# Pair weights and gate row multiplied in as an expert tile leaves PSUM, with two additions left in the combination, and a reordered routing stage

### What does this kernel compute?

```python
def moe(h, router_w, router_b, w_gate_up, w_down):
    hf = h.reshape(B * T, D)
    scores = jax.nn.sigmoid((hf @ router_w).astype(jnp.float32))
    ...
    _, idx = lax.top_k(jnp.where(in_group, sel, MASK_VALUE), TOP_K)
    w = jnp.take_along_axis(scores, idx, axis=-1)
    w = w / jnp.sum(w, axis=-1, keepdims=True)
    combine = jnp.sum(jax.nn.one_hot(idx, N_EXPERTS, dtype=jnp.float32) * w[..., None], axis=1)
    gu = jnp.einsum('nd,edf->nef', hf, w_gate_up)
    g, u = jnp.split(gu, 2, axis=-1)
    act = jax.nn.silu(g) * u * combine[..., None].astype(h.dtype)
    return jnp.einsum('nef,efd->nd', act, w_down).reshape(B, T, D)

def trunk_layer(x, cond, ...):
    ...
    x = x + g1 * (jnp.concatenate([o_a, o_g, o_w], axis=-1) @ w_out)
    h = rms_norm(x, norm2_g) * (1.0 + sc2) + sh2
    x = x + g2 * moe(h, router_w, router_b, w_gate_up, w_down)
```

### What does the change do?

The gate row and the pair weights are applied where an expert tile leaves PSUM. A second set of ten one-hot matmuls sorts the pair weights into slots (`wslot`); two VectorE operations per tile select the gate row of context or latent for each slot (`g2sel`), and the copy out of PSUM becomes one operation with two multiplications. The combination adds the two gathered rows and adds the sum to `x`. Beside it: the router's logits are made in four strips of 32 rows with the router's columns as weights, padded to 32 with zeros, evacuated by ScalarE, and summed by one more matmul; in the first layer the two matmuls that count ranks move ahead of two blocks of the next layer's modulation rows, and the token list ahead of two turns; the weights of expert tile 1 are loaded in the second block, after the first gather has landed. `expertsel` is `p % 32 == j` for 16 experts; `hot_token` and `hot_weight` are new places for one-hot tables, `lgT` one for the evacuated strips.

```diff
@@ -1458,7 +1465,8 @@
                         for cond in range(2):
                             sp.dma_start(lines[:, cond, :], gate_dram[2 * r + cond].partition_broadcast(P))\
                               .then_inc(s_lines, 16)
-                    sp.dma_start(rw, router_w.rearrange("(k p) n -> p k n", p=P)).then_inc(s_rw, 16)
+                    sp.wait_ge(s_rpad, 1)
+                    sp.dma_start(rw[:, :, 0:NE], router_w.rearrange("(k p) n -> p k n", p=P)).then_inc(s_rw, 16)
                     sp.dma_start(rc, route_consts).then_inc(s_rw, 16)
 
                     def store_rows(t):
@@ -1484,12 +1492,10 @@
                         load_win(sp, B_GATES, layer + 1)
                         load_win(sp, B_QI, layer + 1)
                         sp.wait_ge(s_mr, MOD1 * (layer + 2))
-                    sp.wait_ge(s_tab, 1)
-                    load_gate_up(sp, 1, 1, 1)
-                    load_down(sp, 1, 1, 1)
 
                 @block.gpsimd
                 def _(pool):
+                    pool.memset(rw, 0.0).then_inc(s_rpad, 1)
                     clear(pool, front_sems)
                     for t in range(NT):
                         pool.wait_ge(s_n2m, t + 1)
@@ -1529,14 +1535,22 @@
                                 last = pe.transpose(PS[:, 2 + b, col(k)], h2[:, t % 3, col(4 * b + k)], ident)
                             last.then_inc(s_n2t, 1)
 
-                    def logits(t):
+                    def logit_strips(t):
                         pe.wait_ge(s_n2c, 2 * t + 2)
                         if t == 0:
                             pe.wait_ge(s_rw, 2 * 16)
+                        if t >= 2:
+                            pe.wait_ge(s_lse, t - 1)
                         for k in range(KC):
-                            last = pe.matmul(PS[:, 6, t * NE:(t + 1) * NE], hTr[:, t % 2, k, :], rw[:, k, :],
-                                             start=(k == 0), stop=(k == KC - 1))
-                        last.then_inc(s_lg, 1)
+                            strip = slice(32 * (k % 4), 32 * (k % 4) + 32)
+                            last = pe.matmul(PS[strip, 7, col(t % 2)], rw[:, k, :], hTr[:, t % 2, k, :],
+                                             start=(k < 4), stop=(k >= 4), skip_group_check=True)
+                        last.then_inc(s_ls, 1)
+
+                    def logits(t):
+                        pe.wait_ge(s_lse, t + 1)
+                        pe.matmul(PS[:, 6, t * NE:(t + 1) * NE], lgT[:, t % 2, :], expertsel,
+                                  start=True, stop=True).then_inc(s_lg, 1)
 
                     pe.wait_ge(s_wo, 5 * 16)
                     turn_o(0)
@@ -1544,33 +1558,42 @@
                         if t + 1 < NT:
                             turn_o(t + 1)
                         project(t, 0)
+                        if t >= 2:
+                            logits(t - 2)
                         if t >= 1:
                             turn_h(t - 1)
                         project(t, 1)
                         if t >= 1:
-                            logits(t - 1)
+                            logit_strips(t - 1)
                     if layer + 1 < DEPTH:
                         next_mod_rows(pe, 0, 0)
                         next_mod_rows(pe, 1, 0)
+                    logits(NT - 2)
                     turn_h(NT - 1)
+                    logit_strips(NT - 1)
                     logits(NT - 1)
                     if layer + 1 < DEPTH:
                         mod_turn(pe, 0, 4, modrow_next, layer + 1)
-                        next_mod_rows(pe, 2, 0)
-                        mod_turn(pe, 1, 4, modrow_next, layer + 1)
-                        next_mod_rows(pe, 3, 0)
-
                     pe.wait_ge(s_cnt, 1)
                     pe.matmul(PS[:, 7, 0:nte], before, top2, start=True, stop=True)
                     pe.matmul(PS[:, 7, nte:2 * nte], all_ones, top2, start=True, stop=True).then_inc(s_rl, 1)
                     if layer + 1 < DEPTH:
+                        next_mod_rows(pe, 2, 0)
+                        mod_turn(pe, 1, 4, modrow_next, layer + 1)
+                        next_mod_rows(pe, 3, 0)
+                    pe.wait_ge(s_hot, 1)
+                    for n in range(2 * NT):
+                        last = pe.matmul(PS[:, 5, 0:NS], hot_place[:, n, :], hot_token[:, n, :],
+                                         start=(n == 0), stop=(n == 2 * NT - 1))
+                    last.then_inc(s_slt, 1)
+                    if layer + 1 < DEPTH:
                         mod_turn(pe, 2, 4, modrow_next, layer + 1)
                         mod_turn(pe, 3, 4, modrow_next, layer + 1)
-                    pe.wait_ge(s_hot, 1)
+                    pe.wait_ge(s_hotw, 1)
                     for n in range(2 * NT):
-                        last = pe.matmul(PS[:, 5, 0:NS], hot_place[:, n, :], hot_tile[:, n, :],
+                        last = pe.matmul(PS[:, 6, 0:NS], hot_place[:, n, :], hot_weight[:, n, :],
                                          start=(n == 0), stop=(n == 2 * NT - 1))
-                    last.then_inc(s_slt, 1)
+                    last.then_inc(s_slw, 1)
 
                 @block.scalar
                 def _(act):
@@ -1592,23 +1615,33 @@
                         for b in range(2):
                             act.wait_ge(s_n2t, 2 * t + b + 1)
                             if t >= 2:
-                                act.wait_ge(s_lg, t - 1)
+                                act.wait_ge(s_ls, t - 1)
                             act.activation(hTr[:, t % 2, 4 * b:4 * b + 4, :].rearrange("p k n -> p (k n)"),
                                            PS[:, 2 + b, :], ACT.Copy).then_inc(s_n2c, 1)
+
+                    def evac_strips(t):
+                        act.wait_ge(s_ls, t + 1)
+                        if t >= 2:
+                            act.wait_ge(s_lg, t - 1)
+                        act.activation(lgT[:, t % 2, :], PS[:, 7, col(t % 2)], ACT.Copy).then_inc(s_lse, 1)
 
                     evac_o(0)
                     for t in range(NT):
                         if t + 1 < NT:
                             evac_o(t + 1)
+                        if t >= 2:
+                            evac_strips(t - 2)
                         square(t, 0)
                         if t >= 1:
                             evac_h(t - 1)
                         square(t, 1)
                     act.activation(small[:, 0:1], minus_half[:, 0:1], ACT.Sigmoid)
+                    evac_strips(NT - 2)
                     if layer + 1 < DEPTH:
                         for n in range(2):
                             mod_rows_evac(act, n, 0, modrow_next, layer + 1)
                     evac_h(NT - 1)
+                    evac_strips(NT - 1)
                     act.wait_ge(s_lg, NT)
                     act.activation(sc, PS[:, 6, 0:nte], ACT.Sigmoid).then_inc(s_rg, 1)
                     if layer + 1 < DEPTH:
@@ -1724,8 +1757,9 @@
                     link(dve.tensor_tensor(hot_tile, tile_n.unsqueeze(2).to_broadcast(wide), tiles, ALU.is_equal))
                     tokens = rc[:, RC_TOKEN:RC_TOKEN + NT]
                     by_pair = hot_tile.rearrange("p (c t) j -> p c t j", c=2)
+                    token_pair = hot_token.rearrange("p (c t) j -> p c t j", c=2)
                     for cc in range(2):
-                        ins = dve.tensor_tensor(by_pair[:, cc], by_pair[:, cc],
+                        ins = dve.tensor_tensor(token_pair[:, cc], by_pair[:, cc],
                                                 tokens.unsqueeze(2).to_broadcast([P, NT, NS]), ALU.mult)
                     ins.then_inc(s_hot, 1)
 
@@ -1743,16 +1777,22 @@
                     dve.wait_ge(s_slt, 1)
                     dve.tensor_copy(slot_token[:, 0:NS], PS[:, 5, 0:NS])
                     dve.memset(slot_token[:, NS:NS + 1], 0).then_inc(s_tok, 1)
+                    for cc in range(2):
+                        link(dve.tensor_tensor(by_expert(tmp), by_expert(slots),
+                                               slot_f[:, cc, :].unsqueeze(2).to_broadcast([P, NT, NE]), ALU.is_equal))
+                        link(dve.tensor_tensor(tmp, tmp, tv, ALU.mult))
+                        link(dve.tensor_reduce(wpair[:, cc, :], by_expert(tmp), AX.X, ALU.add))
+                    dve.tensor_tensor(hot_weight, hot_tile, wpair.rearrange("p c t -> p (c t)").unsqueeze(2).to_broadcast(wide),
+                                      ALU.mult).then_inc(s_hotw, 1)
                     link(dve.tensor_reduce(looped_f, ef_used[:, 3:NS].rearrange("p (n two) -> p n two", two=2)[:, :, 0],
                                            AX.X, ALU.add))
                     link(dve.tensor_scalar(looped_f, looped_f, 2.0, None, ALU.mult))
                     dve.tensor_copy(tiles_looped, looped_f)
                     dve.tensor_copy(slot_i, slot_f)
-                    for cc in range(2):
-                        link(dve.tensor_tensor(by_expert(tmp), by_expert(slots),
```

(64 more changed lines are left out.)

### What does the profiler show before the change?

How to read it: one execution, slowest core, us unless ns; L and a number is a source line. 1 busy time by engine, 2 the same in 40 slices (tenths; PEclk the granted TensorE clock), 3 DMA queues, 4 the chain that set the end, 5 groups by cost and what they waited for, 6 DMA issues and landing times. The chain is left out here.

```text
span 1520.6 us, 18585 instructions
## 1 busy us (share of the span) xinstructions
PE 1295.4 (85%) x6622; PEld 783.4 (52%) x6623; DVE 577.1 (38%) x1246; ACT 358.0 (24%) x807; POOL 211.0 (14%) x195
## 2 busy tenths in 40 slices
PE   2999996899899679999649999779998955999980
PEld 1567744567745434544235776446774533544530
DVE  0212545677532501111161156267764341111116
ACT  3210002445411111111161000234552110111113
POOL 0000023530100000000120003064100001000004
PEclk9999998999999679999869999999999976999995
DMA  9700004439062769999443000344503214999935
GB/s 352 252 4 4 1 4 166 171 112 322 13 249 83 290 217 342 374 363 372 154 160 110 2 2 4 111 170 161 122 2 133 83 56 176 329 366 367 371 123 213
DMA packets 114568, 262.62 MB, mean 173 GB/s; under 512 B 10280, under 2 KB 19008, under 8 KB 114496
## 3 DMA queue, kind: packets, MB, share of 16 engines
q1 hardware_dynamic: 100816, 211.84, 40.1%
q0 software_dynamic: 8064, 29.36, 5.1%
q10 hardware_dynamic: 5616, 20.45, 3.3%
HBM read 230.38 MB, written 34.41 MB: 174 GB/s over the span
## 5 line engine op out<-in xcount | busy, mean ns | idle before, releaser
L1846 PE MATMUL PS<-W,T 128*128 128x512 f32 x544 | 244.0, 602 | 4.5 <-ACT T L1899 4.5
L1846 PEld LDWEIGHTS PS<-W,T 128*128 128x128 f32 x544 | 104.8, 193 | 136.7 <-issue 131.0
L663 PE MATMUL PS<-W,hT 128*128 128x384 f32 x320 | 129.8, 487 | 0.0
L1864 PE MATMUL PS<-W,T 128*128 128x512 f32 x272 | 126.4, 609 | 1.4 <-ACT T L1923 1.4
L1964 DVE TENSOR_TENSOR T<-PS,T 128x256 f32<-128x256 f32 x34 | 14.5, 426 | 242.9 <-ACT T L1910 242.9
L1516 PE MATMUL PS<-W 128*128 128x512 f32 x240 | 106.5, 593 | 0.0
L630 PE MATMUL PS<-hT,W 128*128 128x512 f32 x192 | 99.5, 600 | 0.0
L1443 POOL DMA_INDIRECT T<-h_rows,T x36 | 34.1, 949 | 393.4 <-PE PS L1836 331.3
L1960 DVE COPY T<-PS 128x1024 f32<-128x1024 f32 x34 | 41.7, 1226 | 120.1 <-PE PS L1864 120.1
L1910 ACT ACTIVATE T<-PS 128x256 f32<-128x256 f32 x34 | 13.1, 386 | 312.9 <-PE PS L1846 312.9
L666 PEld LDWEIGHTS PS<-W,hT 128*128 128x128 f32 x320 | 60.8, 190 | 42.3
(11 more groups left out here) (277 smaller groups left out, 1921.1 us busy)
## 6 DMA issues: line engine op xcount, KB each, us to landing
W<-in_w_gate_up SPq DMA_DIRECT2D x34, 2048.0 KB, 12.4
W<-in_mod_w SPq DMA_DIRECT2D x19, 2048.0 KB, 8.1
W<-in_w_down SPq DMA_DIRECT2D x34, 1024.0 KB, 10.7
y_rows<-T ACTq DMA_DIRECT2D x34, 512.0 KB, 8.6
W<-in_w_in SPq DMA_DIRECT2D x8, 2048.0 KB, 16.1
T<-gate_lines SPq DMA_DIRECT2D x16, 512.0 KB, 8.1
y_rows<-cst SPq DMA_DIRECT2D x1, 7680.0 KB, 33.5
T<-in_mod_w SPq DMA_DIRECT2D x3, 2048.0 KB, 13.6
```

Source lines behind the costliest of these rows:

```text
L663: pe.matmul(out[:, 0:QW].rearrange("p (j v d) -> p j v d", v=KVH, j=G), lhsT, w[:, 0:QW].rearrange("p (v j d) -> p j v d", v=KVH, j=G), st ...
L1846: last = pe.matmul(PS[:, 2 + par, :], hgT[:, par, k, :], w[:, k, :], start=(k == 0), stop=(k == KC - 1))
L1864: last = pe.matmul(PS[:, 6 + b, :], haT[:, par, col(f)], w[:, f, col(b, 512)], start=(f == 0), stop=(f == 1))
```

### What were the times without the change?

| what | value |
|---|---|
| median of 3 runs | 1524.95 us |
| the profiled execution: its own time, and its span | 1522.45 us, 1520.6 us |
| mean granted TensorE clock over the span | 0.936 |
| TensorE matmul busy | 85% |
| VectorE, ScalarE, GpSimd busy | 38%, 24%, 14% |
| first layer: last projection matmuls to first expert tile | 494 to 541 us |
| first layer: expert tiles, then combination and norm | 541 to 750 us, 754 to 790 us |
| second layer: the same three stretches | 1230 to 1273 us, 1273 to 1481 us, 1484 to 1517 us |

### What happened to the run time?

Faster: a run takes 2.3% less time than it did.

The kernel with the change takes 1491.66 us (median of 4 runs, 1490.41 to 1493.04), beside 1526.07 us for the kernel before on the same chip (1523.95 to 1528.46): a ratio of 0.9774, 95% interval 0.9756 to 0.9793, so 34.4 us less. The profiled execution took 1491.03 us, its span is 1489.2 us and its mean granted clock 0.94.

What follows compares the result with a forecast made beforehand. TensorE was taken to bound the kernel in the expert tiles, with the gain around them: logits 11, routing and gather 12, combination 12, together 35 us less, so 1490 us, between 1479 and 1502 us.

Steps and rivals of the forecast that it cites:

- The expert tiles keep their pace: Expert tiles: two added VectorE operations, at most some 2.5 us per tile, fit its waiting; the 34 tiles lose nothing.
- The fear that tile 1 would wait for its later weights: Expert tile 1, weights loaded after the gather: a possible smaller loss of a few us per layer.
- Logits, 11 us: Router logits between projections: strip matmuls save 1 us for each of ten tiles, and 1 more in the second layer's tail.
- 1 us saved for each of ten tiles: Router logits: estimated saving per tile after the extra matmul, from 16 narrow matmuls taking 1.85 us between projections.
- Routing and gather, 12 us: Routing block: about 5 us from moved rank matmuls, some 4 us at the first layer's gather, 3 at the second's.
- Moving the rank matmuls ahead of the modulation rows: First layer's routing: rank matmuls ran at 515.7 with input ready at 508.9; moving them gives about 5 us.
- the new limit: Before the first expert tile: with loads behind the gather, second one-hot matmuls (4.5 us) and the block's end become the limit.
- 7 us forecast: First gather to first expert tile, weights loaded behind it: some 4 us gained in the first layer, 3 in the second.
- Combination, 12 us: Combination: a 1.16 us weighting and a 1.24 us gating operation per tile leave the chain; 12 us in two layers.
- 1 to 2 us were taken off for late gathers: Combination: deduction from the 7.4 us gain of five tiles, where the gathers are late.

### Why was the prediction right, and where its terms were not?

The forecast was 35 us less (1490 us), and 34.4 us were measured. The gain has no single cause. Without the stretch before the first projection, which varies by itself, the two spans differ by 34.4 us: combination 13.4, gather to first tile 8.2, sigmoid to gather 7.8, projections and logits 6.7, expert tiles 1.1, and 2.9 given back in the second layer's mixer. The main cause of the outcome is that four serial stretches around the expert tiles became 36 us shorter, by less work on their chain or, at the gather, by another order of transfers, while the two operations per tile that were added went into VectorE's idle time inside the tiles. Putting back one part at a time raised the median from 1491.7 us by 8.9 us (weights and gate row in the combination), 8.1 (logits), 4.6 and in a second pair of runs 7.2 (loads ahead of the gather, which cost 8.4 and 6.3 us in their own stretch), and 3.2 (order of the first layer, whose runs spread over 6 us).

**The expert tiles keep their pace: right.** Two operations of 0.75 and 1.29 us per tile were added on VectorE. The 34 tiles took 423.7 us before and 422.6 us after, and 423.2 us with the two operations taken out again. Two profiles of the changed kernel differ by 2.5 us here, so the 1.1 us are no effect of the change that is shown. The fear that tile 1 would wait for its later weights did not come true: with the loads behind the gather it began 11.4 to 13.0 us behind tile 0, with the loads ahead of it 11.8 to 12.7 us.

**Logits, 11 us: too high.** The step "1 us saved for each of ten tiles" failed. The strips take 0.65 us for 1.85, and a layer's projections are 2.5 us shorter, but only three of a layer's five tiles have their logits between projections that bound. In the second layer the fourth tile's run beside the last tile's norm on VectorE. From the last projection to the sigmoid the gain was 0.5 us in the first layer and 1.2 us in the second. Measured: 6.7 us, and 7.1 us with the old logits put back. The Trainium skill, "TensorEngine Tiling (Array Packing)", section "Theoretical Speedup", gives up to four times for a dimension of 32 or less. Here 16 instructions fell from 1.85 to 0.65 us, 2.8 times; but the old ones moved 16 columns past weights of 128x128, so this is not that comparison.

**Routing and gather, 12 us: too low, and one limit half misnamed.** Moving the rank matmuls ahead of the modulation rows was to give 5 us; in the first layer the way from the sigmoid to the gather fell by 7.4 us. With the old order put back only 4.0 us returned. The other 3.4 us are not explained by the order: with the old order put back, the modulation rows ahead of the rank matmuls began 1.6 us behind the sigmoid, where in the kernel before it was 3.5 us, and their last two groups took 2.1 us instead of 3.7. Whether another part of the change does this, or the executions differ so by themselves, was not tested.

For the start of the first expert tile the end of the routing block was named as the new limit, held by its second set of ten one-hot matmuls. The block's end it is, but these matmuls are not what holds it. With them taken out, the tile still started 14.1 us (both layers) behind the gather's issue, for 13.8 us with them: they run for 4.4 us while the gathered rows are on their way. By the traces, what holds the block is the second of the two gathers that it issues, the one for tile 1: in 14 of 16 cases (eight profiles, two layers) the first tile began 0.41 us after that gather had landed, and 2.2 to 3.2 us after its own rows had. In the two others VectorE's last operation behind the matmuls was later and ended 0.54 us before the tile. In the six other cases that have these matmuls and no loads ahead of the gather, that operation ended 0.55 to 1.1 us before the tile, so the matmuls would hold the block almost as long if the gather did not. That is why the size, 7 us forecast and 8.2 measured, came out nearly right, by luck.

So the weights of tile 1 cost time because they delay the gathers: with 3 MB issued ahead of them again the distance was 22.2 us, as in the kernel before (22.0), against 13.8; in a second pair of executions it was 21.1 against 14.7. The Trainium skill, "DMA: Bandwidth & Descriptors", section "Queues, rings and completion order", says that each DMA engine takes packets in turn from the queues that have work for it. The traces agree with that as far as a gather beside a load lands later: in the second layer the first gather landed 7.4 to 8.5 us behind its issue with a load in flight, and 4.1 to 4.4 us without.

**Combination, 12 us: a little low, with a price that was not seen.** It gave 13.4 us in both layers. One weighting and five gating operations are 7.4 us a layer; 1 to 2 us were taken off for late gathers, and VectorE waited only 0.5 and 0.6 us for them. But the second layer's mixer became 2.9 us longer. With the old combination put back it took 361.0 us again, as before (361.1), and in all six profiles with the short one it took 363.6 to 364.0 us. In the 6 us behind its start the granted clock was 0.69 instead of 1.00, which I estimate as 1.9 us of work; the other 1.0 us is not traced. That the shorter combination goes with the cold start is shown; why the clock rose in time in one spacing of the same transposes and not in the other is open.

So the sum held by errors that cancel: 4 us too much for the logits and 3 not taken off for the second layer's mixer, 4 too little for routing and gather, 1 for the combination, and 1 in the tiles that varies by itself.

### What carries over to other kernels?

Multiply a per-row factor in where a result is copied anyway, on an engine that waits in that loop, and price the gain in the serial stretch that it leaves: two operations over 128x1024 per tile cost nothing that can be seen in the tiles here, and what they replaced was 13.4 us outside them. Count only those instances of a saving that lie on the bounding engine's path, not all that the code has. Issue the small transfer that everything waits for ahead of the large one that has slack. And look at what else a block must finish before the next one starts: here the first tile waited for the rows of the second, which landed some 2 us behind its own. Issuing that gather in the next block was not tried; it would pay only if the second set of matmuls, which ends almost as late, went too.

### What did the runs show of the hardware?

In the second layer, an indirect gather of 512 KB took 4.1 to 4.4 us from issue to landing with only its neighbour beside it (five profiles), and 7.4 to 8.5 us with 3 MB of loads issued ahead of it (three profiles).

The same kernel's stretch before the first projection took 418.5 us in one execution and 414.1 us in another. A good part of this goes with TensorE's clock. The stretch between 30 and 60 us, in the longer one and then in the other; the last three numbers are the granted clock, the DMA share and GB/s:

```profile
30.00:60.00 30.00, 25.69 (x144) 15.63 (x145) 5.47 (x14) 9.35 (x14) 0.00 (x0) 0.83 0.52 194
```

```profile
30.00:60.00 30.00, 26.45 (x162) 16.17 (x163) 5.34 (x14) 8.59 (x13) 0.00 (x0) 0.94 0.66 247
```

In a third kernel with the same instructions there it was 1.00, and the start took 412.5 us; in the four profiles with 0.83 it took 417.1 to 418.5 us. The Trainium skill, "TensorE: Matmul & The Clock Gate", Part 1, says that the number of matmuls at the low clock differs between runs of one kernel; these profiles agree. Stages should therefore be compared from a common event on, and not from the start of the span. Even then, a stretch that begins at the low clock can differ by 2 us from one execution to the next, as the first layer's expert tiles do.
